# A hybrid decoder block with 32 experts: other pieces for the ring of expert weights, another order in the last expert

**Profiler page.** How to read it: one execution, slowest core, us unless ns; L and a number is a source line. 1 busy time by engine, 2 the same in 40 slices (tenths; PEclk the granted TensorE clock), 3 DMA queues, 4 the chain that set the end, 5 groups by cost and what they waited for, 6 DMA issues and landing times.

```text
span 1396.1 us, 15551 instructions
## 1 busy us (share of the span) xinstructions
PE 1244.9 (89%) x5896; PEld 664.7 (48%) x5896; DVE 483.1 (35%) x836; ACT 268.7 (19%) x499; POOL 70.8 (5%) x81
## 2 busy tenths in 40 slices
PE   6898998899979999889899889988998989898986
PEld 6797886688866533333333333333333333333332
DVE  6594435355552142222322223222232222232225
ACT  4528263343422100000000000000000000000002
POOL 3210000000000000000000000000000000000000
PEclk9997999799977999999999999999999999999997
DMA  6330733165454699999999999999999999999992
GB/s 225 131 121 1 135 108 121 62 240 181 184 238 177 267 429 428 429 430 428 429 429 429 428 429 428 428 428 429 428 428 428 429 429 428 430 430 428 428 429 112
DMA packets 62954, 454.27 MB, mean 325 GB/s; under 512 B 5547, under 2 KB 26316, under 8 KB 37708
## 3 DMA queue, kind: packets, MB, share of 16 engines
q1 hardware_dynamic: 61628, 451.83, 79.2%
q10 hardware_dynamic: 1296, 2.02, 0.4%
HBM read 451.35 MB, written 2.49 MB: 325 GB/s over the span
## 4 chain that ended last, share of the span: by engine, by line
DMA 42%; PE 24%; issue 1%; SPq 1%; DVE 1%; ACT 0%; DVEq 0%; POOL 0%; ACTq 0%
DMA ring_mem<-in_w_up 42%; PE psum L1529 18%; PE psum L1547 2%; PE psum L1530 1%; PE psum L1500 1%; SPq L376 1%; PE psum L1559 0%; DVE ring_mem L1230 0%; PE psum L1538 0%; DVE arena L1193 0%; PE psum L1560 0%; DVE arena L1186 0%; PE psum L1505 0%; ACT arena L720 0%; DVEq L67 0%
## 5 line engine op out<-in xcount | busy, mean ns | idle before, releaser
L1529 PE MATMUL psum<-ring_mem,arena 128*64 128x512 f32 x1024 | 472.0, 616 | 66.6 <-DMA ring_mem<-in_w_up 64.8
L1530 PE MATMUL psum<-ring_mem,arena 128*64 128x512 f32 x1024 | 473.2, 617 | 0.0
L1529 PEld LDWEIGHTS psum<-ring_mem,arena 128*64 128x64 f32 x1024 | 141.5, 141 | 369.1 <-issue 367.1
L1547 PE MATMUL psum<-ring_mem,arena 128*64 128x512 f32 x1024 | 239.5, 622 | 0.7 <-ACT arena L724 0.7
L1186 DVE SCALAR_TENSOR_TENSOR arena<-psum,arena 64x512 f32<-64x512 f32 x32 | 24.2, 757 | 487.8 <-ACT arena L720 487.7
L1193 DVE TENSOR_TENSOR arena<-psum,arena 128x512 f32<-128x512 f32 x256 | 156.0, 682 | 1.9 <-PE psum L1560 0.9
L1547 PEld LDWEIGHTS psum<-ring_mem,arena 128*64 128x64 f32 x1024 | 73.9, 143 | 150.9 <-issue 150.9
L1530 PEld LDWEIGHTS psum<-ring_mem,arena 128*64 128x64 f32 x1024 | 141.6, 142 | 0.0
L1270 PE MATMUL psum<-arena,ring_mem 128*128 128x256 f32 x512 | 114.8, 386 | 2.7 <-DMA ring_mem<-in_w_in 2.7
L720 ACT ACTIVATE arena<-psum,arena 64x512 f32<-64x512 f32 x32 | 21.8, 682 | 487.9 <-PE psum L1530 487.9
L1270 PEld LDWEIGHTS psum<-arena,ring_mem 128*128 128x128 f32 x512 | 98.6, 194 | 16.9 <-DMA ring_mem<-in_w_in 2.9
(11 more groups left out here) (317 smaller groups left out, 1023.0 us busy)
## 6 DMA issues: line engine op xcount, KB each, us to landing
ring_mem<-in_w_down SPq DMA_DIRECT2D x64, 2048.0 KB, 18.2
ring_mem<-in_w_gate SPq DMA_DIRECT2D x64, 2048.0 KB, 16.1
ring_mem<-in_w_up SPq DMA_DIRECT2D x64, 2048.0 KB, 20.5
ring_mem<-in_w_in SPq DMA_DIRECT2D x9, 2048.0 KB, 9.6
ring_mem<-in_w_out SPq DMA_DIRECT2D x8, 2048.0 KB, 7.9
arena<-in_x SPq DMA_DIRECT2D x4, 1024.0 KB, 5.9
ring_mem<-in_w_glu SPq DMA_DIRECT2D x2, 2048.0 KB, 7.9
arena<-bias_skew SPq DMA_DIRECT2D x8, 256.0 KB, 14.7
```

Of the source, the lines that this page charges most:

```text
L1529: g = mm(psum[0:64, 0, :], hs[:, 8 * half + c, :], wg[:, c, :], start=st, stop=sp_)
L1530: u = mm(psum[64:128, 0, :], hs[:, 8 * half + c, :], wu[:, c, :], start=st, stop=sp_)
L1547: last = mm(psum[64 * (n % 2):64 * (n % 2) + 64, 2 + n // 2, :], hid[:, 2 * half + c, :], w[:, c, 512 * n:512 * n + 512], start=(half == 0 ...
```

**Starting point.**

| what | value |
|---|---|
| time, median of 3 | 1394.63 us (1385.38 to 1401.14) |
| profiled execution | 1397.93 us, its span 1396.1 us |
| PE busy | 1244.9 us, 89% of the span |
| DVE busy | 483.1 us, 35% |
| ACT busy | 268.7 us, 19% |
| POOL busy | 70.8 us, 5% |
| bytes moved | 454.27 MB in 62954 packets |
| mean granted TensorE clock | 0.939 of full speed |

**Task.**

```python
for g in range(N_EXPERT_GROUPS):                       # 4 groups of 8 experts
    gate = jnp.einsum('td,edf->tef', t, w_gate[g])     # t: 256 x 2048, w_gate[g]: 8 x 2048 x 512
    up = jnp.einsum('td,edf->tef', t, w_up[g])
    wgt = (expert_w * group_mask[:, g:g + 1])[..., None]   # two experts per token are not zero
    hid = (jax.nn.silu(gate) * up) * wgt
    out = out + jnp.einsum('tef,efd->td', hid, w_down[g])  # w_down[g]: 8 x 512 x 2048
...
x = x + out
y = x * lax.rsqrt(jnp.mean(x * x, axis=-1, keepdims=True) + EPS)
return y * g_final
```

**Modification.**

- A ring piece of gate and up now holds four chunks of both, in two transfers of 1 MB into one slot; there are four such pieces an expert. The rows that are contiguous in memory are 8 KB long, not 16 KB.
- A down piece holds all four chunks of rows, but half of the columns: 4 KB in a row, not 16 KB.
- TensorE runs the first half of the combination of the expert before between the third and the fourth gate and up piece, and three of the four columns of its second half behind the fourth.
- The high parts of the down result are copied after each down piece.
- The last combination goes by column halves, and in eight PSUM steps over six banks. GpSimd multiplies the first 1024 columns by the gain, ScalarE scales them by the root, VectorE does the other 1024 as before; a first Sqrt is run ahead of the squares.

```diff
@@ -306,16 +307,17 @@
 
-        GATE_A, UP_A, GATE_B, UP_B, DOWN_A, DOWN_B = range(6)
+        ROWS4 = range(4)
+        DOWN_A, DOWN_B = 4, 5
...
-        def expert_source(k, e):
-            e1 = bass.ds(e, 1)
-            if k in (GATE_A, GATE_B):
-                return a["w_gate"].rearrange("e (p c) f -> e p c f", p=P)[e1, :, 8 * (k == GATE_B):8 * (k == GATE_B) + 8, :]
-            if k in (UP_A, UP_B):
-                return a["w_up"].rearrange("e (p c) f -> e p c f", p=P)[e1, :, 8 * (k == UP_B):8 * (k == UP_B) + 8, :]
-            return a["w_down"].rearrange("e (p c) d -> e p c d", p=P)[e1, :, 2 * (k == DOWN_B):2 * (k == DOWN_B) + 2, :]
+        LAST_ROWS = [(h, b, g) for h in range(2) for b in range(TB) for g in range(2)]
+        LAST_BANKS = (4, 5, 6, 7, 0, 1, 4, 5)
...
+        def gate_up_source(name, k, e):
+            return a[name].rearrange("e (p c) f -> e p c f", p=P)[:, :, 4 * k:4 * k + 4, :][bass.ds(e, 1)]
...
+        def down_source(k, e):
+            return a["w_down"].rearrange("e (p c) d -> e p c d", p=P)[:, :, :, 1024 * (k - DOWN_A):1024 * (k - DOWN_A) + 1024][bass.ds(e, 1)]
...
@@ -371,9 +373,16 @@
 
+            def load_piece(slot, arrived, e, k):
+                if k in ROWS4:
+                    for i, name in enumerate(("w_gate", "w_up")):
+                        sp.dma_start(slot[:, 2048 * i:2048 * i + 2048].rearrange("p (c n) -> p c n", c=4), gate_up_source(name, k, e)
+                                     ).then_inc(arrived, 16)
+                else:
+                    sp.dma_start(slot.rearrange("p (c n) -> p c n", c=4), down_source(k, e)).then_inc(arrived, 16)
...
             def piece_of(e, k):
-                chunks = 2 if k >= DOWN_A else 8
-                sp.dma_start(slot3(ring_of(k), chunks), expert_source(k, e)).then_inc(landed[ring_of(k)], 16)
+                load_piece(ring[ring_of(k)], landed[ring_of(k)], e, k)
...
@@ -384,11 +393,11 @@
             sp.wait_ge(consumed, NPRE - 1)
-            piece_of(0, GATE_A)
-            piece_of(0, UP_A)
+            piece_of(0, 0)
+            piece_of(0, 1)
             sp.wait_ge(consumed, NPRE)
-            piece_of(0, GATE_B)
-            piece_of(0, UP_B)
+            piece_of(0, 2)
+            piece_of(0, 3)
...
@@ -398,9 +407,8 @@
             for b in range(TB):
-                for h in range(2):
-                    sp.wait_ge(fin_ready, 2 * b + h + 1)
-                    cols = slice(1024 * h, 1024 * h + 1024)
+                for done, cols in ((fin_first, slice(0, 1024)), (fin_ready, slice(1024, D))):
+                    sp.wait_ge(done, b + 1)
...
@@ -485,6 +493,11 @@
+            pool.wait_ge(gfin_in, 16)
+            for b in range(TB):
+                pool.wait_ge(summed, 8 * nx + (8 * NE + 2 * b + 2))
+                pool.tensor_tensor(result[:, b, 0:1024], x1[:, b, 0:1024], g_fin[:, 0:1024], ALU.mult).then_inc(gained, 1)
...
@@ -722,8 +735,8 @@
                 nc_s.copy(hid[:, :, :], psum[:, 1, :].rearrange("p (m t) -> p m t", m=4)[:, :, P - CAP:P]).then_inc(hid_ready, 1)
-                sc.wait_ge(consumed, RING * block_no + (NPRE + 6))
                 for h in range(2):
+                    sc.wait_ge(consumed, RING * block_no + (NPRE + 5 + h))
...
@@ -745,14 +758,20 @@
                     hidden_and_rows(j + NE)
+            nc_s.activation(stat[:, 26:27], half_pi[:, :], ACT.Sqrt).then_inc(fin_root, 1)
+            for i, (h, b, g) in enumerate(LAST_ROWS):
+                n = 2 * h + g
+                sc.wait_ge(summed, 8 * nx + (8 * NE + i + 1))
+                if i >= 2:
+                    sc.wait_ge(fin_sq, i - 1)
+                nc_s.activation(sel[:, i % 2, :], x1[:, b, 512 * n:512 * n + 512], ACT.Square, accum_out=tok_sq[:, b, n:n + 1]).then_inc(fin_sq, 1)
             for b in range(TB):
-                for n in range(4):
-                    sc.wait_ge(summed, 8 * nx + (8 * NE + 4 * b + n + 1))
-                    if 4 * b + n >= 2:
-                        sc.wait_ge(fin_sq, 5 * b + n - 1)
-                    nc_s.activation(sel[:, n % 2, :], x1[:, b, 512 * n:512 * n + 512], ACT.Square, accum_out=tok_sq[:, b, n:n + 1]).then_inc(fin_sq, 1)
                 sc.wait_ge(fin_rt, b + 1)
-                nc_s.activation(stat[:, 28 + b:29 + b], stat[:, 26 + b:27 + b], ACT.Sqrt).then_inc(fin_sq, 1)
+                nc_s.activation(stat[:, 28 + b:29 + b], stat[:, 26 + b:27 + b], ACT.Sqrt).then_inc(fin_root, 1)
+            for b in range(TB):
+                sc.wait_ge(fin_rstd, b + 1)
+                sc.wait_ge(gained, b + 1)
+                nc_s.activation(result[:, b, 0:1024], result[:, b, 0:1024], ACT.Copy, scale=stat[:, 30 + b:31 + b]).then_inc(fin_first, 1)
...
@@ -1215,19 +1234,22 @@
                     places_and_rows(j + NE, row_of_x[:, bass.ds(j, 1)])
-            add_rows(nx + (NE - 1))
...
+            for i, (h, b, g) in enumerate(LAST_ROWS):
+                v.wait_ge(comb_mm, 8 * nx + (8 * (NE - 1) + i + 1))
+                xs = x1[:, b, 1024 * h + 512 * g:1024 * h + 512 * g + 512]
+                TT(xs, psum[:, LAST_BANKS[i], :], xs, ALU.add).then_inc(summed, 1)
...
+            v.wait_ge(fin_root, 1)
+            v.wait_ge(gfin_in, 16)
             for b in range(TB):
-                v.wait_ge(fin_sq, 5 * b + 4)
+                v.wait_ge(fin_sq, 6 + 2 * b)
...
                 TS(stat[:, 26 + b:27 + b], stat[:, 24 + b:25 + b], 1.0 / D, EPS, ALU.mult, ALU.add).then_inc(fin_rt, 1)
-                v.wait_ge(fin_sq, 5 * b + 5)
-                link(nv.reciprocal(stat[:, 30 + b:31 + b], stat[:, 28 + b:29 + b]))
-                if b == 0:
-                    v.wait_ge(gfin_in, 16)
-                for h in range(2):
-                    cols = slice(1024 * h, 1024 * h + 1024)
-                    STT(result[:, b, cols], x1[:, b, cols], stat[:, 30 + b:31 + b], g_fin[:, cols], ALU.mult, ALU.mult).then_inc(fin_ready, 1)
+            for b in range(TB):
+                v.wait_ge(fin_root, b + 2)
+                nv.reciprocal(stat[:, 30 + b:31 + b], stat[:, 28 + b:29 + b]).then_inc(fin_rstd, 1)
+                v.wait_ge(fin_rstd, b + 1)
+                STT(result[:, b, 1024:D], x1[:, b, 1024:D], stat[:, 30 + b:31 + b], g_fin[:, 1024:D], ALU.mult, ALU.mult).then_inc(fin_ready, 1)
...
@@ -1515,21 +1537,18 @@
             def weights(block_no, k):
+                arrivals = 32 if k in ROWS4 else 16
                 pre = 16 * len([m for m in range(NPRE) if m % PRE == ring_of(k)]) if ring_of(k) < PRE else 0
-                pe.wait_ge(landed[ring_of(k)], 16 * block_no + (pre + 16))
+                pe.wait_ge(landed[ring_of(k)], arrivals * block_no + (pre + arrivals))
...
 
-            def gate_and_up(block_no):
-                pe.wait_ge(hs_ready, block_no + 1)
-                for half, (kg, ku) in enumerate(((GATE_A, UP_A), (GATE_B, UP_B))):
-                    wg = weights(block_no, kg).rearrange("p (c n) -> p c n", c=8)
-                    wu = weights(block_no, ku).rearrange("p (c n) -> p c n", c=8)
-                    for c in range(8):
-                        st, sp_ = half == 0 and c == 0, half == 1 and c == 7
-                        g = mm(psum[0:64, 0, :], hs[:, 8 * half + c, :], wg[:, c, :], start=st, stop=sp_)
-                        u = mm(psum[64:128, 0, :], hs[:, 8 * half + c, :], wu[:, c, :], start=st, stop=sp_)
-                    g.then_inc(consumed, 1)
-                    u.then_inc(consumed, 1)
+            def gate_and_up(block_no, q, rows):
+                w = weights(block_no, q).rearrange("p (m c n) -> p m c n", m=2, c=4)
+                for c in range(4):
+                    st, sp_ = q == c == 0, q == c == 3
+                    mm(psum[0:64, 0, :], rows[:, 4 * q + c, :], w[:, 0, c, :], start=st, stop=sp_)
+                    last = mm(psum[64:128, 0, :], rows[:, 4 * q + c, :], w[:, 1, c, :], start=st, stop=sp_)
+                last.then_inc(consumed, 1)
...
@@ -1541,18 +1560,15 @@
                 for half, k in enumerate((DOWN_A, DOWN_B)):
-                    w = weights(block_no, k).rearrange("p (c n) -> p c n", c=2)
-                    for c in range(2):
-                        for n in range(4):
-                            last = mm(psum[64 * (n % 2):64 * (n % 2) + 64, 2 + n // 2, :], hid[:, 2 * half + c, :],
-                                      w[:, c, 512 * n:512 * n + 512], start=(half == 0 and c == 0), stop=(half == 1 and c == 1))
+                    w = weights(block_no, k).rearrange("p (c n) -> p c n", c=4)
+                    for c in range(4):
+                        for g in range(2):
+                            last = mm(psum[64 * g:64 * g + 64, 2 + half, :], hid[:, c, :], w[:, c, 512 * g:512 * g + 512],
+                                      start=(c == 0), stop=(c == 3))
...
 
-            def combine(block_no, b):
-                if b == 0:
-                    pe.wait_ge(y_lo_ready, 2 * block_no + 2)
-                    pe.wait_ge(place_ready, block_no + 1)
-                for n in range(4):
```

(33 more changed lines are left out.)

**Estimate beforehand.** The prediction took weight transfers at 429 GB/s to bound the experts' stretch. It summed 1394.6 - 12 (6.5 down product, 5 ending, about 1 bubble) + 7 (shorter packets) = 1389.6, so 1389 us, range 1376 to 1404.

**After the run.** Change in run time: +3.6%.

The changed kernel took 1446.51 us (median of 4, 1433.35 to 1448.87) against 1394.76 us: ratio 1.0357, 95% interval 1.0271 to 1.0443. It is slower by about 52 us, outside the range that was given.

What follows compares the result with a forecast made beforehand.

Steps and rivals of the forecast that it cites:

- The stretch of the experts is bound by its transfers, so reordering TensorE there buys nothing.: From about 475 to 1366 us: weight transfers set the time; the new TensorE order gains at most a 1 us bubble.
- Shorter packets cost 3.5 ns each, 9 us, counted as 7.: Expert weight stream: 80 more packets per engine and expert, 0.28 us each expert, about plus 9 us, counted as 7.
- Four chunks instead of eight behind the last landing: minus 6.5 us.: Last expert, after its fourth piece lands: fewer matmuls remain, so the down product ends at 1372.5, not 1378.9: minus 6.5 us.
- The first column half is added, squared and multiplied before, only four additions follow; minus 5 us.: From the last down product to the end: fewer additions and shared scalings, about 12.2 us instead of 17.2, minus 5.
- The rival named, all pieces at 410 GB/s and 1426 us,: Whole expert stream at the 2 KB rows' rate: adds 43 us to 939, giving 1426 us; slower by over 1% got 0.14.

**Why the prediction was wrong.**

The prediction gave 1389 us (1376 to 1404), and the kernel took 1446.5. Point by point:

- **"The stretch of the experts is bound by its transfers, so reordering TensorE there buys nothing." This step failed.** TensorE was idle for a tenth of that stretch; that is the room it had, 25.8 us of work against 29.4 us of transfer per expert, and a reorder can use it up. Nobody had followed the new order across the engines. The four matmul pairs that were moved ahead of the fourth piece were, before, what TensorE did while ScalarE and VectorE worked on the hidden rows. Now it had nothing there but columns that need additions by VectorE, and VectorE's own order, which the change left alone, has them behind the hidden rows. That is a 2.5 us gap, after which the granted clock fell to 0.5 for over 6 us. TensorE's work became 30.7 us per expert, all on the path. This is the main cause: the new order alone, in the old kernel, took 1445.8 us, ratio 1.0355, with the whole loss; and with the four additions of the first half moved ahead of the hidden rows on VectorE, TensorE's new order kept, the changed kernel fell from 1446.5 to 1404.5 us.
- **The price of the gap.** Of the 5 us more per expert, about 3.2 are order and wait (1.1 us of combination ahead of the fourth piece, and 6.9 instead of 4.8 us from its end to the down product), 1.6 the down product at the lower clock. No run separates the gap from the slow clock behind it; both went when the additions were moved. In every expert looked at the clock fell about 1 us after the gap had ended, with matmuls running again, and came back after 6 us of matmuls without a pause. With the gap gone the mean clock of 300 us was 1.00. The Trainium skill, TensorE: Matmul & The Clock Gate, "What's actually happening", puts it as "the default state is throttled, and activity releases the throttle"; the return to full clock agrees. A long gap is not the only way to lose it, though: with the old order put back in the changed kernel no wait was over 1.3 us, and the clock still fell to 0.5 in some experts, for about four microseconds (mean 0.98). Why there and not with the additions moved stays open.
- **"Shorter packets cost 3.5 ns each, 9 us, counted as 7." Right mechanism, mis-sized term: 9 to 10 ns each, 22 us.** With all new pieces, but either the old order on TensorE or the four additions moved, the stream ran at 418 GB/s: 0.74 us more per expert for 80 more packets per DMA engine (one packet a row). In the old kernel the shorter rows of the down pieces alone added 13.3 us to the span behind the second expert's first down piece, those of gate and up alone 7.6 us. The estimate came from one microsecond at 410 GB/s in the middle of a transfer of 2 KB rows. Longer stretches of those transfers in the kernel before read otherwise:

```profile
296.00:304.00 8.00, 8.00 (x47) 7.32 (x46) 1.86 (x1) 3.87 (x3) 1.18 (x2) 0.79 1.05 393
...
320.00:324.00 4.00, 4.00 (x20) 3.30 (x19) 1.23 (x2) 2.50 (x2) 0.00 (x0) 1.00 1.05 402
```

  At 393 GB/s a packet of 2 KB takes 83.4 ns against 76.4 at 429, 7.0 ns more; at 402 GB/s it is 5.1 ns. Times 80 packets and 32 experts that is an estimate of 13 to 18 us, nearer to the 22 us measured, though not all of it. In the changed kernel itself this loss is not seen, since TensorE's 30.7 us per expert cover the 30.1 us of the stream: with the old rows and the new order the time was the same, 1445.8 us.
- **"Four chunks instead of eight behind the last landing: minus 6.5 us." Right**, where transfers set the pace. In the changed kernel with the four additions moved, 13.9 us passed from the fourth landing to the end of the down product, instead of 20.9 before, minus 7.0. In the changed kernel it did not exist, because TensorE ran behind its transfers.
- **"The first column half is added, squared and multiplied before, only four additions follow; minus 5 us." This step failed too: minus 0.8** (16.4 us from the end of the down product, in the changed kernel with the additions moved, instead of 17.2 before). The matmuls of its combination stand on TensorE behind the whole down product, and its additions stand on VectorE behind the low part of the second half, so all eight additions come last and take 4.88 us, as before. They start 2.0 us behind the down product instead of 2.8; that is the 0.8. From the last addition on, sharing the scaling over three engines saves 2.4 us (end of the scaling 4.0 us behind the additions instead of 6.4), and the stores take it back. The tail after, with two windows of the stores:

```profile
1428.92 0.50 PE L1630 MATMUL psum<-x_parts 64*128 64x512 f32 x2
...
1429.66 0.69 DVE L1220 TENSOR_TENSOR x_parts<-psum,x_parts 128x512 fp32r<-128x512 f32 x1 [2.74 <-ACT x_parts L740]
...
1431.05 4.88 DVE L1240 TENSOR_TENSOR arena<-psum,arena 128x512 f32<-128x512 f32 x8 [0.70 <-issue]
...
1432.42 4.68 POOL L500 TENSOR_TENSOR ring_mem<-arena 128x1024 f32<-128x1024 f32 x2 [48.65 <-DVE arena L1240]
...
1438.46 2.93 SPq L412 DMA_DIRECT2D out_block<-ring_mem  x4
...
1438.66 1.28 DVE L1252 SCALAR_TENSOR_TENSOR ring_mem<-arena,stat 128x1024 f32<-128x1024 f32 x1
```

```profile
1442.00:1443.00 1.00, 0.00 (x0) 0.00 (x0) 0.00 (x0) 0.00 (x0) 0.00 (x0) 0.50 1.04 418
1443.00:1444.00 1.00, 0.00 (x0) 0.00 (x0) 0.00 (x0) 0.00 (x0) 0.00 (x0) 0.50 1.01 406
```

  Four stores of 512 KB now come together and run one behind the other at about 405 GB/s; before, they lay between the scalings, which hid half of them. The span ends 9.5 us after the last addition in both kernels.
- **The rival named, all pieces at 410 GB/s and 1426 us,** is refuted as a cause: the 410 GB/s of the changed kernel are TensorE's pace. The old kernel with the new order alone ran its stream at 409 GB/s with 16 KB rows, and the new pieces without the gap ran at 418. The prediction gave the stretch from 475 to 1366 us, 891 us long, as 939 us. That is the transfer time of all 32 experts, whose first pieces are issued from 372 us on; only this rival used it.

**What to carry to other kernels.**

Before moving work on an engine that "has room", write down its cycle when nothing starves it (here 25.8 us, visible at the start of the stream) against the limit (29.4 us), and follow each moved instruction to what releases it on the other engines, in their program order. Work that fills a wait is worth its time plus the wait, and on TensorE the clock as well. A cost per packet is read from a long saturated stretch, not from the best microsecond; and a gain in front of stores counts only if the stores do not queue up behind it.

**What the runs showed of the hardware.**

- A DMA share of 1.01 does not say that the transfers are the limit: it was 1.01 both at 429 GB/s with TensorE waiting, and at 410 GB/s with TensorE never waiting for a piece.
- HBM reads in rows of 16 KB ran at 429 GB/s, 8 KB for two thirds of the bytes 424, 4 KB for one third 422, both 418. With both that is 9 to 10 ns per packet of an engine, whether by the length of a row or by its distance to the next. The Trainium skill, DMA: Bandwidth & Descriptors, "Specifications", gives 512 B as the smallest transfer for line rate; by that neither kind would cost anything, and the measurement decides here.
- A gap of 2.5 us on TensorE in every expert was followed by over 6 us at half the clock. With waits of at most 1.3 us, three or four an expert, the mean granted clock was 1.00 in one kernel (four additions first) and 0.98 in another (old order put back), where it fell to 0.5 in some experts.
- GpSimd took 2.34 us for a product of 128x1024 floats (4.68 us for two), VectorE 1.28 us for one with a scale in it.
